# The output step of a two-pass retention in another order on four engines

## The edit

In `outs`, the order of the pieces is changed on all four engines; the pieces themselves compute what they did.

- TensorE: the projection of the first half of step i+1's queries (chunk `j` = 1) is issued in iteration i, behind the gates of step i. Each iteration begins with the second half of step i's queries; then rows (i-2), states and turns (i-1), gates (i), half of the next queries, the turn back (i-3), scores (i-1). The gates are no longer split in two by the rows.
- VectorE: the rotation of step i's queries (`dve_rope`) comes first in the iteration and not last but one; the masked scores (`qkm`) come ahead of the small operations that form the variance. Behind these the normalization `xn` follows directly.
- ScalarE: the copy to `yT` (i-3) moves ahead of the `Ln` and `Exp` of the norm (i-2), and of the two copies `S1b` the first goes behind the gate's `Silu` and the second to the end.
- GpSimd: the scaled keys `kd` are made one step ahead, between `qtok` (i) and the gated product `ry` (i-2).

```diff
+        def pe_queries(pe, p, i, j):
+            if j == 1:
+                if i >= 2:
+                    pe.wait_ge(*r_qrot.at(p, i - 2))
+                else:
+                    pe.wait_ge(*r_rot.at(p, NS - 1))
+            c = outs[i] + j
+            for k in range(8):
+                m = pe.matmul(banks[i % 2][:, j * 256:(j + 1) * 256], hT[:, k, c * 128:(c + 1) * 128], rwq[:, k, 0:256], k == 0, k == 7)
+            if j == 0:
+                m.then_inc(*r_q.up((p, i)))
+
+        def pe_retgates(pe, p, i):
+            if i >= 2:
+                pe.wait_ge(*r_zs.at(p, i - 2))
+            else:
+                pe.wait_ge(*r_vt.at(p, NS - 1))
+            for j in (1, 0):
+                c = outs[i] + j
+                for k in range(8):
+                    m = pe.matmul(banks[2 + i % 2][:, j * 256:(j + 1) * 256], hT[:, k, c * 128:(c + 1) * 128], rwq[:, k, 256:512], k == 0, k == 7)
+            m.then_inc(*r_z.up((p, i)))
+
+        def pe_rows(pe, p, n):
+            c0 = outs[n] - OWN0
+            pe.wait_ge(*r_q01.at(p, n))
+            pe.wait_ge(*r_S0b.at(p, OWN1 - 1))
+            if n == 0:
+                pe.wait_ge(*r_S1.at(p, "far"))
+            else:
+                pe.wait_ge(*r_of.at(p, n - 1))
+            if n >= 2:
+                pe.wait_ge(*r_yT.at(p, n - 2))
+            pe.wait_ge(*r_S1b.at(p, outs[n]))
+            pe.wait_ge(*r_qkm.at(p, n))
+            for jj in range(2):
+                for h in range(2):
+                    o = banks[7][:, (2 * jj + h) * 128:(2 * jj + h + 1) * 128]
+                    pe.matmul(o, qkm[:, 2 * jj + h, :], vown[:, c0 + jj, h, :], True, False)
+                    pe.matmul(o, q01[n % 2][:, 0, 2 * jj + h, :], S0b[:, c0 + jj, h, :], False, False)
+                    m = pe.matmul(o, q01[n % 2][:, 1, 2 * jj + h, :], S1b[n % 2][:, jj, h, :], False, True)
+            m.then_inc(*r_o.up((p, n)))
+
+        def pe_states(pe, p, n):
+            c0 = outs[n] - OWN0
+            if n >= 1:
+                pe.wait_ge(*r_S1.at(p, outs[n - 1] - 1))
+            else:
+                pe.wait_ge(*r_S0.at(p, OWN1 - 1))
+            pe.wait_ge(*r_kd1.at(p, n))
+            for jj in ((1, 0) if n < NO - 1 else (1,)):
+                for h in range(2):
+                    m = pe.matmul(banks[5][:, (2 * jj + h) * 128:(2 * jj + h + 1) * 128], kd[n % 2][:, jj, h, :], vown[:, c0 + jj, h, :])
+            m.then_inc(*r_kv1.up((p, n)))
+
+        def pe_turns(pe, p, n):
+            c0 = outs[n] - OWN0
+            if n >= 1:
+                pe.wait_ge(*r_kq.at(p, n - 1))
+            else:
+                pe.wait_ge(*r_S0.at(p, OWN1 - 1))
+            pe.wait_ge(*r_qt.at(p, n))
+            for g in range(4):
+                pe.transpose(bank16(4)[:, g * 128:(g + 1) * 128], kown[:, c0 + g // 2, g % 2, :], idb[:])
+            for g in range(4):
+                m = pe.transpose(bank16(4)[:, (4 + g) * 128:(5 + g) * 128], qtok[:, g // 2, g % 2, :], idb[:])
+            m.then_inc(*r_tr.up((p, n)))
+
+        def pe_retscores(pe, p, n):
+            if n >= 1:
+                pe.wait_ge(*r_qkm.at(p, n - 1))
+            else:
+                pe.wait_ge(*r_S1.at(p, "far"))
+            pe.wait_ge(*r_kq.at(p, n))
+            for g in range(4):
+                m = pe.matmul(banks[6][:, g * 128:(g + 1) * 128], kqT[n % 2][:, 0, g, :], kqT[n % 2][:, 1, g, :])
+            m.then_inc(*r_qk.up((p, n)))
+
+        def pe_back(pe, p, n):
+            pe.wait_ge(*r_of.at(p, min(n + 1, NO - 1)))
+            pe.wait_ge(*r_y.at(p, n))
+            for g in range(4):
+                m = pe.transpose(bank16(7)[:, g * 128:(g + 1) * 128], ry[:, g, :], idb[:])
+            m.then_inc(*r_yp.up((p, n)))
+
         def pe_outs(pe, p):
 
             pe.wait_ge(*d_rwq.at(p))
+            pe_queries(pe, p, 0, 1)
             for i in range(NO + 3):
-                for j in (1, 0):
-                    if i < NO:
-                        c = outs[i] + j
-                        if j == 1:
-                            if i >= 2:
-                                pe.wait_ge(*r_qrot.at(p, i - 2))
-                                pe.wait_ge(*r_zs.at(p, i - 2))
-                            else:
-                                pe.wait_ge(*r_rot.at(p, NS - 1))
-                                pe.wait_ge(*r_vt.at(p, NS - 1))
-                        for k in range(8):
-                            m = pe.matmul(banks[i % 2][:, j * 256:(j + 1) * 256], hT[:, k, c * 128:(c + 1) * 128], rwq[:, k, 0:256], k == 0, k == 7)
...
-                    if j == 1 and 0 <= i - 2 < NO:
...
-                    if j == 1 and 0 <= i - 1 < NO:
...
-                    if j == 0 and 0 <= i - 1 < NO:
...
-                    if j == 0 and 0 <= i - 3 < NO:
-                        n = i - 3
-                        pe.wait_ge(*r_y.at(p, n))
-                        pe.wait_ge(*r_of.at(p, min(n + 1, NO - 1)))
-                        if n >= 1:
-                            pe.wait_ge(*r_yT.at(p, n - 1))
-                        for g in range(4):
-                            m = pe.transpose(bank16(7)[:, g * 128:(g + 1) * 128], ry[:, g, :], idb[:])
-                        m.then_inc(*r_yp.up((p, n)))
+                if i < NO:
+                    pe_queries(pe, p, i, 0)
+                if 0 <= i - 2 < NO:
+                    pe_rows(pe, p, i - 2)
+                if 0 <= i - 1 < NO:
+                    pe_states(pe, p, i - 1)
+                    pe_turns(pe, p, i - 1)
+                if i < NO:
+                    pe_retgates(pe, p, i)
+                if i + 1 < NO:
+                    pe_queries(pe, p, i + 1, 1)
+                if 0 <= i - 3 < NO:
+                    pe_back(pe, p, i - 3)
+                if 0 <= i - 1 < NO:
+                    pe_retscores(pe, p, i - 1)
 
@@ -1487,11 +1512,6 @@
                 if 0 <= n < NO:
                     act.wait_ge(*r_tr.at(p, n))
                     act.copy(kqT[n % 2][:].rearrange("p a g x -> p (a g x)"), bank16(4)[:, :]).then_inc(*r_kq.up((p, n)))
-                    c0 = outs[n]
-                    for c in (c0, c0 - 1):
-                        if c >= OWN0:
-                            act.wait_ge(*r_S1.at(p, c))
-                            act.copy(S1b[n % 2 if c == c0 else (n + 1) % 2][:, c - OWN0 & 1, :, :], S1f[c % 2][:]).then_inc(*r_S1b.up((p, c)))
                 if i < NO:
                     act.wait_ge(*r_z.at(p, i))
                     if i >= 3:
@@ -1499,6 +1519,14 @@
                     elif p:
                         act.wait_ge(*r_y.at(p - 1, NO - 1))
                     act.activation(fl(rzs[i % 3][:]), banks[2 + i % 2][:, :], AF.Silu).then_inc(*r_zs.up((p, i)))
+                if 0 <= n < NO:
+                    act_S1b(act, p, n, outs[n])
+                n = i - 3
+                if 0 <= n < NO:
+                    act.wait_ge(*r_yp.at(p, n))
+                    o0 = (outs[n] - OWN0) * 128
+                    act.copy(yT[:, 4 + 2 * p:6 + 2 * p, o0:o0 + 256].rearrange("p h (j x) -> p j h x", x=128),
+                             bank16(7)[:, 0:512].rearrange("p (j h x) -> p j h x", j=2, h=2)).then_inc(*r_yT.up((p, n)))
                 n = i - 2
                 if 0 <= n < NO:
                     st = rst[n % 2]
@@ -1506,12 +1534,13 @@
                     act.activation(st[:, 3, :], st[:, 1, :], AF.Ln, bias=EPS).then_inc(*r_rs.up(("ln", p, n)))
                     act.wait_ge(*r_rs.at("ln", p, n))
                     act.activation(st[:, 3, :], st[:, 3, :], AF.Exp, scale=-0.5).then_inc(*r_rs.up((p, n)))
-                n = i - 3
-                if 0 <= n < NO:
-                    act.wait_ge(*r_yp.at(p, n))
-                    o0 = (outs[n] - OWN0) * 128
-                    act.copy(yT[:, 4 + 2 * p:6 + 2 * p, o0:o0 + 256].rearrange("p h (j x) -> p j h x", x=128),
-                             bank16(7)[:, 0:512].rearrange("p (j h x) -> p j h x", j=2, h=2)).then_inc(*r_yT.up((p, n)))
+                n = i - 1
+                if 0 <= n < NO and outs[n] - 1 >= OWN0:
+                    act_S1b(act, p, n, outs[n] - 1)
+
+        def act_S1b(act, p, n, c):
+            act.wait_ge(*r_S1.at(p, c))
+            act.copy(S1b[n % 2 if c == outs[n] else (n + 1) % 2][:, c - OWN0 & 1, :, :], S1f[c % 2][:]).then_inc(*r_S1b.up((p, c)))
 
         def act_norm(act, blk):
             i = blk % 2
@@ -1946,6 +1975,11 @@
 
         def dve_outs(dve, p):
             for i in range(NO + 3):
+                if i < NO:
+                    if i == 0:
+                        dve.wait_ge(*r_kt.at(p, NS - 1))
+                    dve.wait_ge(*r_q.at(p, i))
+                    dve_rope(dve, i % 2, banks[i % 2], outs[i]).then_inc(*r_qrot.up((p, i)))
                 n = i - 1
                 if 0 <= n < NO:
                     dve.wait_ge(*r_kv1.at(p, n))
@@ -1968,22 +2002,19 @@
                     dve.wait_ge(*r_of.at(p, n))
                     dve.tensor_reduce(st[:, 0, :], of[n % 2][:])
```

(66 more changed lines are left out.)

## The program it belongs to

```python
def retention_chunkwise(q, k, v, log_gamma):
    ...
    decay = jnp.where(diff >= 0, jnp.exp(lg[:, :, None] * jnp.maximum(diff, 0.0)), 0.0)
    xi = jnp.exp(lg * (pos + 1.0))
    zeta = jnp.exp(lg * (CHUNK - 1.0 - pos))
    g_chunk = jnp.exp(lg * CHUNK)[..., None]
    inner = jnp.einsum('nbhij,nbhjv->nbhiv', jnp.einsum('nbhid,nbhjd->nbhij', qc, kc) * decay, vc)

    def step(R, xs):
        q_c, k_c, v_c = xs
        o = jnp.einsum('bhik,bhkv->bhiv', q_c * xi[..., None], R)
        R = g_chunk * R + jnp.einsum('bhjk,bhjv->bhkv', k_c * zeta[..., None], v_c)
        return R, o
...
    rq = apply_rope(rq.reshape(b, tl, N_HEADS_RET, HEAD_DIM), cos, sin)
    rk = apply_rope(rk.reshape(b, tl, N_HEADS_RET, HEAD_DIM), cos, sin) * (HEAD_DIM ** -0.5)
    ...
    r_f = retention_chunkwise(rq, rk, rv, lg[0])
    r_b = to_bwd(retention_chunkwise(to_bwd(rq), to_bwd(rk), to_bwd(rv), lg[1]))
    o_ret = head_group_norm(r_f + r_b, ret_norm_g) * jax.nn.silu(rg.reshape(b, tl, N_HEADS_RET, HEAD_DIM))
```

## The kernel as it stood

| what | value |
|---|---|
| time, median of 3 runs | 1855.26 us (lowest 1853.11) |
| the profiled execution's own time | 1853.26 us |
| its span (slowest core; all cores 1827.7 to 1851.6) | 1851.6 us |
| first matmul of the first `outs`, last transposes of the second | 1047.6 us, 1267.59 us |
| busy over the span: PE, DVE, ACT, POOL | 86%, 55%, 48%, 30% |
| busy in 1060 to 1115 us: PE, DVE, ACT, POOL | 36.48, 44.99, 40.60, 36.03 of 55 us |
| granted TensorE clock, whole span, and in 1060 to 1115 us | 0.934, 0.90 of full |

### One profiled run, no edit

How to read it: one execution, slowest core, us unless ns; L and a number is a source line. 1 busy time by engine, 2 the same in 40 slices (tenths; PEclk the granted TensorE clock), 3 DMA queues, 4 the chain that set the end, 5 groups by cost and what they waited for, 6 DMA issues and landing times. The chain is left out here.

```text
span 1851.6 us, 35510 instructions; the slowest of 8 cores (1827.7 to 1851.6 us)
## 1 busy us (share of the span) xinstructions
PE 1585.3 (86%) x14022; PEld 1005.4 (54%) x14174; DVE 1012.4 (55%) x2653; ACT 889.7 (48%) x2265; POOL 559.7 (30%) x766
## 2 busy tenths in 40 slices
PE   6448999999998999899948967962788999999998
PEld 1434567667765766556727856851343444444443
DVE  0432367887798879766743684575345232232212
ACT  2743466777677667644561472372333233242211
POOL 0011243354425333322234665663011011021110
PEclk9558999999999999999968997995899999999999
DMA  9750100100100000233313101004899599498591
GB/s 289 215 120 1 18 2 8 13 8 2 19 2 8 2 8 2 85 100 104 104 20 54 24 1 24 1 1 130 184 201 209 128 114 137 114 119 121 92 124 46
DMA packets 156628, 136.66 MB, mean 74 GB/s; under 512 B 22320, under 2 KB 139824, under 8 KB 156464
## 3 DMA queue, kind: packets, MB, share of 16 engines
q0 software_dynamic: 118816, 55.68, 25.1%
q1 hardware_dynamic: 37648, 78.70, 13.3%
HBM read 181.65 MB, written 8.39 MB: 103 GB/s over the span
## 5 line engine op out<-in xcount | busy, mean ns | idle before, releaser
L137 DVE CAST_PREDICATED yT<-lm,bank 128x256 bf16<-128x256 uint8 (+1 forms) x728 | 281.7, 409 | 124.6 <-PE bank L106 120.8
L106 PE MATMUL bank<-yT,wst 128*128 128x512 bf16 x1380 | 311.6, 383 | 14.6 <-DMA wst<-w_fi 11.1
L106 PEld LDWEIGHTS bank<-yT,wst 128*128 128x128 bf16 x1408 | 138.2, 99 | 181.5 <-issue 16.3
L115 ACT CAST Xs<-bank 128x256 bf16<-128x256 f32 x624 | 206.7, 377 | 45.3 <-PE bank L106 42.4
L146 POOL DMA_DIRECT2D wst<-w_fi x88 | 77.9, 891 | 438.2 <-PE bank L106 432.0
L106 PE MATMUL bank<-hT,wqk 128*128 128x512 bf16 (+2 forms) x677 | 188.1, 366 | 3.0 <-ACT Lrow L115 1.2
L121 DVE TENSOR_TENSOR aT<-bank,sg 128x512 bf16<-128x512 f32 x88 | 60.9, 692 | 227.6 <-PE bank L106 192.4
L106 PEld LDWEIGHTS bank<-yT,Xs 128*128 128x128 bf16 x1248 | 103.0, 97 | 134.4 <-ACT Xs L115 86.2
L106 PE MATMUL bank<-yT,Xs 128*128 128x64 bf16 x1248 | 155.1, 195 | 20.0 <-ACT Xs L115 16.9
L106 PE MATMUL bank<-yT,Mn 128*128 128x128 bf16 x1248 | 157.3, 221 | 10.8 <-DVE yT L137 1.7
L112 ACT ACTIVATE sg<-bank 128x512 bf16<-128x512 f32 x88 | 52.5, 597 | 226.5 <-PE bank L106 226.3
(11 more groups left out here) (243 smaller groups left out, 3358.9 us busy)
## 6 DMA issues: line engine op xcount, KB each, us to landing
wst<-w_fi POOLq DMA_DIRECT2D x88, 512.0 KB, 9.9
xt<-xs SPq DMA_DIRECT2D x34, 512.0 KB, 6.9
ob<-w_fo SPq DMA_DIRECT2D x22, 512.0 KB, 8.4
kT<-ada_w SPq DMA_DIRECT2D x8, 1024.0 KB, 5.1
vtok<-ada_w SPq DMA_DIRECT2D x8, 1024.0 KB, 5.2
x<-xo SPq DMA_DIRECT2D x16, 512.0 KB, 9.9
out<-ob SPq DMA_DIRECT2D x16, 512.0 KB, 2.9
adw<-ada_w SPq DMA_DIRECT2D x2, 2048.0 KB, 13.7
```

Source lines behind the costliest of these rows:

```text
L106: return self.carry(self.real.matmul(out, lhsT, rhs, start=start, stop=stop)) if self.real else Nothing()
L115: return self.carry(self.real.copy(out, in_)) if self.real else Nothing()
L137: return self.carry(self.real.copy_predicated(out, mask, data)) if self.real else Nothing()
```

## Measured

Run time went down by 1.1%.

The changed kernel took 1834.93 us in the median of 4 runs (lowest 1830.02), the kernel before 1854.18 us beside it; the ratio is 0.9888, 95% interval 0.9864 to 0.9912, so 20.8 us less (1854.18 x 0.0112). The kernel is faster by the interval, and within 2%.

The account below looks back on a forecast made before the run. A loop through bank 7, with the output rows waiting for the copy to yT, held each 8.87 us step; VectorE would then bound it at 7.3 + 0.4 = 7.7 us. 14 x 1.15 = 16 us less: 1839 us, between 1829 and 1852.

Parts of the forecast that it names:

- The copy to `yT` behind table load, Ln and Exp holds the step: Retention's output stages: output rows wait 2 us and more for this copy in most steps; moving it gains 1.7 us or more.
- Ln and Exp wait for the variance in the kernel before: Output stages, old order: ScalarE's Ln and Exp, 0.44 us, wait for VectorE's variance, ahead of the copy to yT.
- VectorE's new order is a small cost, 0.4 us a step: Output stages: normalization directly behind the variance leaves VectorE idle an estimated 0.4 us a step during Ln and Exp.
- The table load does not wait for the variance: ScalarE in the output stages: the load proceeds without the variance, so VectorE idles only an estimated 0.4 us a step.
- the strongest way to the other side: Output stages: VectorE finds ScalarE late, waits over 2 us a step; 9.5 us a step, kernel about 1864 us.
- The loop gives way to the fullest engine, 7.7 us a step: Output stages: VectorE then sets the step, 7.3 us of work plus 0.4 idle, 7.7 us against 8.87.
- 14 periods of 1.15 us, 16 us in all: Both output stages, 8 steps a half: about 14 full periods, each 1.15 us shorter, 16 us in all.
- Both stages reach the end: All of the two output stages' 16 us shortens the kernel, since each stage has all engines behind it.
- Rotated queries and scaled keys come sooner, so that the turns need not wait: Output stages: rotated queries and scaled keys are ready sooner, so the turns need not wait for them; no size given.

## Review

### Why the time was predicted well and the cause only in part

The changed kernel was forecast at 1839 us and took 1834.93. The main cause: VectorE's and ScalarE's new orders, together. With these two alone on the kernel before, the two output stages took 16.1 us less and the kernel's time was 0.9921 of before; that is 16.1 of the 19.3 us that the whole change saved in these stages. In the changed kernel the output rows no longer wait for `yT`, and a step in the middle of a stage is 7.67 us, of which VectorE works 6.99; before, these steps were 7.67 to 11.2 us. Neither works alone: with ScalarE's alone the ratio was 1.0022, with VectorE's alone 1.0115, and with ScalarE's or VectorE's put back in the changed kernel it was 1.0002 or 0.9990. TensorE's new order gave the other 3.4 us of the stages, though the intervals of the ratios with and without it overlap (0.9888 and 0.9914); GpSimd's earlier keys gave nothing that can be measured. Each of the two orders holds more than one move (`yT` earlier and the `S1b` copies later; the rotation first and the masked scores ahead of the variance). What each move is worth was not measured; what is said of it below is read from the traces.

- **The copy to `yT` behind table load, Ln and Exp holds the step: necessary, but not the cause by itself.** This is the step of the prediction that failed. I read the largest wait of the output rows as the limit. With ScalarE's new order alone, in which that copy comes ahead, the stages became 3.8 us longer, and the middle steps of the first stage stayed as they were (9.17 us in the mean after 9.14). A second loop lay right beneath: the rotation came late on VectorE, so GpSimd's `qtok`, the turns (1.90 us idle), the turned queries (1.82 us), the scores and the masked scores came late, and only behind these VectorE rotated again, 8.99 us after the last time. The trace of before had the same delay, as the wait of `qtok` for the rotation (2.42 us in one step) and as VectorE's wait for the states, which TensorE formed behind the turns (3.8 us in 38 us); the prediction gave it no price. It also had Ln and Exp wait for the variance in the kernel before. They did not: in five steps from 1073 to 1110 us the variance was ready 0.9 to 2.4 us ahead of Ln, and the table load behind the Silu held Ln.
- **VectorE's new order is a small cost, 0.4 us a step: wrong sign in effect.** The idle time was sized about right, 0.51 us. But rotating first takes the delay out of the second loop, and with VectorE's old order put back in the changed kernel nearly the whole gain was gone (ratio 0.9990). What held that kernel was not the second loop, as VectorE waited only 0.2 us in 38 for the scores; it was VectorE's own work, 8.1 us a step instead of 6.99, because its normalization ran beside GpSimd's `qtok` and scaled keys (687 ns an instruction instead of 342, 1.4 us a step). In the kernel before an instruction of it took 518 ns, so there the new order saves 0.7 us a step for the four. Of the variance's small operations one now takes 955 ns instead of 161 and another 612 instead of 1008, which takes back 0.4 us. VectorE's work came down from the 7.3 us a step counted on to 6.99.
- **The two orders need each other; the prediction had ScalarE's as the gain and VectorE's as its price.** With VectorE's new order alone a step took 11.33 us in one loop: the rotation waited 3.44 us for the second half of the queries, and behind it came the states, ScalarE's `S1b` copies, a table load, the Silu, the second table load, Ln, Exp, `yT` and the rows. The variance was ready 1.4 us ahead of Ln and did not hold it. With ScalarE's old order in the changed kernel, the variance did hold Ln and with it `yT` and the rows, and one step was 9.87 us.
- **The table load does not wait for the variance: right.** It began at 1090.12 us, the variance ended at 1092.43 us, and Ln started at 1092.46 us. This also decided against the strongest way to the other side, in which VectorE waits over 2 us a step for ScalarE.
- **The loop gives way to the fullest engine, 7.7 us a step: right.** The steps are 7.67 to 7.69 us: 6.99 us of work, 0.51 us of waiting for Ln and Exp, and 0.17 us of small gaps. That the sum came out so exactly is partly luck: it was 7.3 us of work and 0.4 of waiting, so the work was 0.3 us too large, and the wait and the gaps 0.3 too small.
- **14 periods of 1.15 us, 16 us in all: right in kind, a little small.** The stages gave 19.3 us and the kernel 20.8 us. The term that was mis-sized is the gain of a period (8.87 - 7.7 is 1.17, and it measured 1.31): the step before came from two steps, 7.67 and 10.06 us, and those at the ends were left out. Over all 14 intervals between output rows the mean fell from 8.64 to 7.33 us, 18.3 us in all. The first interval of a stage is 5.47 us, against 7.3 to 7.4, and the last of the second stage 6.2, against 7.1 to 7.4; the last of the first stage gained nothing (8.0 us in both). The five steps between them in the first stage were 9.12 us long in the mean on the core that was slowest before, and 7.77 us on the one that was slowest after. Another 0.9 us was gained ahead of the first rows of the first stage, where the prediction had no term.
- **Both stages reach the end: right.** The kernel gained 20.8 us (16.3 to 25.2 by the interval of the ratio) where the stages gained 19.3, and the `sums` stage between them kept its 67 to 68 us.
- **Rotated queries and scaled keys come sooner, so that the turns need not wait: half right.** The turns' wait for `qtok` has no line in four steps of the changed kernel, so the queries do come sooner. The keys do not matter: with GpSimd's old order in the changed kernel the ratio was 0.9880.

### What to carry to other kernels

When several engines run a software pipeline, several loops of nearly equal length lie one upon another; cutting the one that the longest wait shows uncovers the next, and can gain nothing or lose. List every loop that closes within a step, with the operations between two instances of the same instruction, and ask of a new order on one engine what it puts late and who on another engine waits for that: VectorE's rotation first made the states late, and ScalarE's old order let their copies hold the Silu, Ln, `yT` and the rows. Ask also what each instruction will run beside in the new order, as its own time can change with that. Test parts both ways, alone on the old kernel and put back in the new one; either kind alone would have given a wrong account of this change. Then look at what holds each of these kernels, as a gain that is lost again need not be lost to the loop that the change was meant to cut.

### What the runs showed of the hardware

- Some of VectorE's operations took up to six times as long beside GpSimd's. The same float32 normalization instruction (128x128, SBUF to SBUF) took 342 ns in the changed kernel, where GpSimd stands still in it, and 696 ns in the mean with VectorE's old order in the changed kernel, where `qtok` or the scaled keys run at the time. A float32 `tensor_tensor` of 128x4 took 161 ns alone and 955 ns beside GpSimd's scaled keys. The Trainium skill, "SBUF — State Buffer", section "Who interferes with whom", says that the two engines share a pair of ports, that a VectorE instruction with two SBUF inputs contends with a GpSimd one that reads SBUF, and that in a two-port mode one fully blocks the other. By that rule a stall should end with the other engine's instruction, and the trace agrees: that `tensor_tensor` began at 1083.61 us and ended at 1084.56 us, as GpSimd's scaled keys did (1083.51 us and 1.04 us, to 1084.55).
- Over whole steps TensorE's granted clock was lower where TensorE waited longer: 0.98 in the changed kernel and 0.78 with VectorE's new order alone, where TensorE waited some 4 us a step for `yT`; it is a mix of the two levels, 1.2 and 2.4 GHz. With VectorE's new order alone 16 matmuls of queries and gates took 2.50 us where the granted clock was 0.76, and 1.91 us where it was 1.00. With ScalarE's alone they took 3.62 us at 0.50, the level of 1.2 GHz, in that kernel's long step; TensorE had waited 1.65 us ahead of the rows and 1.90 us ahead of the turns just before.
